# Storing the finished rows of an encoder layer from ScalarE's queue instead of SyncE's

### What is the reference?

```python
x = x + mix @ w_out                      # gated recurrence and differential attention
x = x + cross_attention(rms_norm(x), rms_norm(mem))
x = x + hier_moe(rms_norm(x), ...)       # every token goes to 2 of 32 experts
# inside hier_moe, the last step: out[token] += ys[slot] * slot_w[slot]
y = rms_norm(x) * g_final
```

### What does the change do?

The loop of stores is taken out of SP's program, which now goes from the last load to its final wait. The same ten stores are issued in ACT's program: behind the norm of tile t stands the store of tile t - 1, and the last tile's store follows the loop. Nothing else is altered; the transfers have the same size, source and target.

```diff
@@ block.sync
                 for t in range(NT):
                     for c in range(2):
                         sp.dma_start(y_of(t, c), y_rows[c * T + t * P:c * T + (t + 1) * P, :]).then_inc(y_in[t], 16)
-                for t in range(NT):
-                    sp.wait_ge(end_done, t + 1)
-                    sp.dma_start(rows_of(outputs, t // 2, t % 2), y_of(t, 0)).then_inc(end_stored, 16)
                 sp.wait_ge(end_stored, 16 * NT)
@@ block.scalar
                 done.then_inc(diag_done, 1)
+
+                def store_out(t):
+                    act.wait_ge(end_done, t + 1)
+                    act.dma_start(rows_of(outputs, t // 2, t % 2), y_of(t, 0)).then_inc(end_stored, 16)
+
                 for t in range(NT):
                     n = NT + t
...
                     act.drain()
                     act.activation(rstd[:, n:n + 1], rstd[:, n:n + 1], ACT.Exp, scale=-0.5).then_inc(end_rstd_done, 1)
+                    if t:
+                        store_out(t - 1)
+                store_out(NT - 1)
```

### Where does the old version spend its time?

One profiled execution on the slowest core, in us unless ns is written; L12 is line 12 of the kernel. 1 busy time (PEld: TensorE's weight loads), 2 busy tenths in 40 slices (PEclk: granted clock), 3 DMA queues, 4 the chain that ended last, 5 costly groups with the idle time before them and its releaser, 6 DMA issues.

```text
span 1994.2 us, 33163 instructions
## 1 busy us (share of the span) xinstructions
PE 1905.7 (96%) x11584; PEld 1579.7 (79%) x11584; DVE 1470.9 (74%) x2097; ACT 1225.4 (61%) x1962; POOL 283.6 (14%) x390
## 2 busy tenths in 40 slices
PE   7989999997999899999998999999999999999994
PEld 6868888886888676778887888887888888888882
DVE  5447766777999688777311455578999999999985
ACT  6452577417998698653222333227888888888873
POOL 0220012210000121111000000000222222222210
PEclk9999999998999999999999999989999999999997
DMA  6493334677665631344234322438999999999998
GB/s 202 164 315 120 106 120 145 222 257 222 203 201 181 222 121 62 112 146 145 98 124 161 117 102 90 155 134 293 377 378 389 388 380 378 382 389 379 397 368 329
DMA packets 183961, 452.53 MB, mean 227 GB/s; under 512 B 21088, under 2 KB 105440, under 8 KB 157984
## 3 DMA queue, kind: packets, MB, share of 16 engines
q1 hardware_dynamic: 150448, 346.44, 48.4%
q0 software_dynamic: 33392, 104.50, 14.2%
HBM read 364.88 MB, written 99.61 MB: 233 GB/s over the span
## 4 chain that ended last, share of the span: by engine, by line
PE 43%; ACT 7%; issue 7%; DVE 6%; DVEq 1%; DMA 1%; SPq 1%; ACTq 1%; POOLq 0%
PE cross_ot_ps L113 4%; PE cross_out_ps L113 3%; PE cross_out_ps L115 3%; PE cross_out_ps L114 3%; PE cross_ot_ps L115 3%; PE cross_ot_ps L114 3%; PE amq_banks L113 3%; PE amq_banks L115 3%; PE amq_banks L114 3%; ACT w_w_low L2804 3%; PE amq_banks L2281 2%; PE amq_banks L2262 2%; ACT w_w_high L2804 2%; DVE w_w_low L3037 2%; PE cross_ot_ps L3216 2%
## 5 line engine op out<-in xcount | busy, mean ns | idle before, releaser
L113 PE MATMUL cross_ot_ps<-w_w_high,cross_o_high 128*128 128x512 f32 x528 | 213.5, 404 | 3.9 <-DVE w_w_low L3037 2.1
L115 PE MATMUL cross_ot_ps<-w_w_high,cross_o_low 128*128 128x512 f32 x528 | 207.1, 392 | 0.0
L3037 DVE TENSOR_TENSOR cross_low_up<-cross_raw_up,w_w_high 128x2048 fp32r<-128x2048 f32 x66 | 148.3, 2288 | 9.7 <-ACT w_w_high L2804 9.6
L3037 DVE TENSOR_TENSOR w_w_low<-cross_raw_gate,w_w_high 128x2048 fp32r<-128x2048 f32 x68 | 152.3, 2279 | 0.0
L3037 DVE TENSOR_TENSOR cross_low_down<-cross_raw_down,w_w_low 128x2048 fp32r<-128x2048 f32 x64 | 143.5, 2282 | 0.0
L2804 ACT ACTIVATE w_w_high<-cross_raw_gate 128x2048 fp32r<-128x2048 f32 x68 | 126.2, 1908 | 0.0
L113 PEld LDWEIGHTS cross_ot_ps<-w_w_high,cross_o_high 128*128 128x128 f32 x528 | 99.9, 189 | 29.0 <-DVE w_w_low L3037 6.9
L2804 ACT ACTIVATE w_w_high<-cross_raw_up 128x2048 fp32r<-128x2048 f32 x66 | 122.5, 1907 | 0.3 <-issue 0.3
L2804 ACT ACTIVATE w_w_low<-cross_raw_down 128x2048 fp32r<-128x2048 f32 x64 | 119.0, 1914 | 0.0
L115 PEld LDWEIGHTS cross_ot_ps<-w_w_high,cross_o_low 128*128 128x128 f32 x528 | 99.7, 189 | 21.5
L114 PE MATMUL cross_ot_ps<-w_w_low,cross_o_high 128*128 128x512 f32 x264 | 104.1, 394 | 0.0
(11 more groups left out here) (547 smaller groups left out, 5469.6 us busy)
## 6 DMA issues: line engine op xcount, KB each, us to landing
cross_raw_gate<-in_w_gate_dram SPq DMA_DIRECT2D x66, 1024.0 KB, 7.6
cross_raw_up<-in_w_up_dram SPq DMA_DIRECT2D x66, 1024.0 KB, 9.2
cross_raw_down<-in_w_down_dram SPq DMA_DIRECT2D x64, 1024.0 KB, 8.8
front_pair_raw<-in_w_in_dram SPq DMA_DIRECT2D x9, 1024.0 KB, 7.0
cross_y_kept<-y_rows SPq DMA_DIRECT2D x16, 512.0 KB, 9.6
front_raw<-in_w_in_dram SPq DMA_DIRECT2D x10, 512.0 KB, 5.3
k_t<-front_staged POOLq DMA_DIRECT2D x20, 256.0 KB, 2.6
lf_t<-front_staged_lf POOLq DMA_DIRECT2D x20, 256.0 KB, 2.9
```

Source lines behind the costliest of these rows:

```text
L113: pe.matmul(out, lhs[0], rhs[0], start=first, stop=False)
L115: return pe.matmul(out, lhs[1], rhs[0], start=False, stop=last)
L3037: dve.tensor_tensor(w_low[s][:, cols], raw[s][:, cols], w_high[s][:, cols].bitcast(F32), ALU.subtract).then_inc(w_low_done[s], 1)
```

### How long did it take before?

| what | value |
|---|---|
| median of 3 runs (lowest to highest) | 1995.02 us (1994.83 to 1995.24) |
| the profiled execution's own time | 1995.95 us |
| its span, first to last instruction | 1994.2 us |
| share of the span: PE, DVE, ACT, POOL busy | 96%, 74%, 61%, 14% |
| data moved | 452.53 MB, mean 227 GB/s |
| loads `cross_y_kept<-y_rows` and `cross_y_kept_rest<-y_rows` | 16 and 4 of 512 KB, median 9.6 and 16.6 us from issue to landing |
| stores `out_dram<-cross_y_kept` and `out_dram<-cross_y_kept_rest` | 8 and 2 of 512 KB, median 11.2 and 3.5 us from issue to landing |

### Faster or slower?

Run time stayed within half a per cent, up by 0.20%.

The changed kernel takes 1999.56 us (median of 18 runs, 1997.11 to 2003.38) against 1995.23 us for the kernel before beside it (median of 18, 1992.37 to 2000.76). The ratio is 1.0020, with a 95% interval of 1.0014 to 1.0026: slower by 2.8 to 5.2 us, by 4.0 us at the middle. The runs scatter by several us, most of it from before the last stage: over the 13 traces of this document the stage begins anywhere from 1951.2 to 1956.6 us. In the first pair it begins 3.5 us sooner in the changed kernel, though nothing before it was edited. I therefore compare the stage by itself, from the start of the first sum on VectorE to the end of the last scaling. It is 1988.71 - 1954.70 = 34.0 us before and 1990.72 - 1951.22 = 39.5 us changed. A time "into the stage" counts from that start.

The account below looks back on a forecast made before the run. The prediction took tile 7's loads, with 0.47 us of slack, to bound the last stage's end: 4.7 us of delay less 0.5 of slack gives 4.2, so 1995.02 + 4.2 = 1999.2 us, range 1995.0 to 2001.5.

Parts of the forecast that it names:

- What ends last, and who waits for loads: Last stage: the end is DVE's last scaling plus one store; PE, not DVE, waits for loads, for tiles 5 and 7.
- y7: Tile 7's loads in the last stage, which PE waits for until 74.0; said to have only 0.47 us of slack.
- Stores get ahead of y7, 1.24 us each: Last stage's DMA queues: 3.8 stores served ahead of tile 7's loads, each delaying them 1.24 us, to 78.7.
- a store's data start about 1.1 us behind its issue: Early stores beside queued loads: store 2's data start at about 66.0, so tile 5's loads land 1.9 us later.
- y5: Tile 5's loads in the last stage, which PE waits for until 68.9; forecast to land 1.9 us later, at 70.8.
- land within 4 to 7 us: Sign in the changed profile: stores issued on ACT's queue land within 4 to 7 us and not 17.
- I take 0, and keep 1.7 us as a rival: TensorE's clock after pausing for tile 5's loads: 1.7 us of lost work falls on tile 5, hidden, so 0.
- the clock falls on tile 7: Rival: a pause over 2.5 us ahead of tile 7 makes norm 7 1.7 us later; +5.9, 2000.9 us, chance 0.12.
- The stores served early save nothing at the end: End of the span: the store backlog was already gone before the last store, which landed in 3.2 us; gain nothing.
- The rival of stalls: ACT stalls about 1 us on several store issues, delaying norms 7 and 9; +5.5 to 6.5, 2001.0 us, chance 0.08.
- As full as before until about 88: Sign in the changed profile: the DMA engines stay as full as before until about 88 in the last stage.
- the stores do not get ahead: Rival: the loads keep their order ahead of ACT's stores, so the end stays; +0, 1995.0 us, chance 0.20.

Follow-up runs that it names:

- e5_order: Kernel before, all stores on SyncE, with the loads of tiles 8 and 9 issued ahead of tile 7's; stage 40.3 us, ratio 1.0035.
- e4_two: Changed kernel with only stores 0 and 1 on ScalarE, the rest on SyncE behind all loads; stage 36.1 us, ratio 1.0010 to the kernel before.
- e9_first_four: Changed kernel with only stores 0 to 3 on ScalarE, the rest on SyncE behind all loads; stage 37.2 us, ratio 1.0034 to the kernel before.
- the repeats: The kernel before and the changed kernel, both unaltered, traced a second time; not timed, stages 34.0 us and 38.1 us.
- e1_hold: Changed kernel with no store issued on ScalarE until norm 6 is done, then stores 0 to 5 at once; stage 41.0 us, ratio 1.0017 to before.
- r_after: The changed kernel, unaltered, traced a second time; not timed, stage 38.1 us.
- e2_turn: Changed kernel with 34 idle transposes on TensorE ahead of its wait for tile 7's loads; stage 37.5 us, ratio 1.0016 to the kernel before.
- e7_late_six: Changed kernel with stores 0 to 3 on SyncE behind all loads and 4 to 9 on ScalarE; stage 35.5 us, ratio 0.9999 to the kernel before.
- e8_warm: e7_late_six plus 84 idle transposes on TensorE before the first loads land; stage 34.1 us, ratio 0.9999 to the kernel before.

### Why was the prediction right, and where it was not?

- **What ends last, and who waits for loads: right.** Scale 7 was the place. It waits for norm 7, which waits for y7; e5_order reproduces the loss by y7's lateness alone.
- **Stores get ahead of y7, 1.24 us each: right.** I took 3.8 of them and 4.7 us; the first trace has 4.2 us (3.3 to 3.8 stores by the bytes moved), the second 2.8. e4_two gives 1.2 us for each of two.
- **The step "a store's data start about 1.1 us behind its issue", with y5 late by 1.9 us: wrong.** They started 4.0 us behind the issue of store 0, and y5 was late by 0.1 us. I took the delay from a lone store and used the scatter's 9.9 us only to take a little off. For a start beside full DMA engines the scatter was the nearer row. For the same reason the sign "land within 4 to 7 us" failed: the first four stores took 7.6 to 8.3 us.
- **The step "I take 0, and keep 1.7 us as a rival" for the clock: wrong,** and for that reason. My cover was that a slow tile 5 would end ahead of y7. With y5 in time TensorE was not slowed there but paused ahead of tile 7, for 3.83 us, and the products cost 1.8 us more. This is the rival "the clock falls on tile 7", by its mechanism and nearly its price. In e9_first_four a pause of 3.38 us left the clock at 1.00, so it is a cost of some executions and not of all.
- **The sum.** In the first trace 4.2 + 1.8 - 0.5 = 5.5 us against my 4.7 - 0.5 = 4.2. The medians differ by 4.3 us and the ratio says 4.0. That the forecast of +4.2 is so near is in part luck, from misses of opposite sign: the clock on one side, fewer stores ahead and a quicker last store on the other.
- **"The stores served early save nothing at the end": wrong by 0.6 us,** and by 1.0 us in the repeats. The last store landed in 2.6 us in both traces of the changed kernel, against 3.2 and 3.6 us. Its data began 0.7 to 0.8 us behind the issue in all four; in the kernel before single packets of SyncE's queue still moved for 0.6 us or more behind the bulk. Whose packets they were no row says.
- **ScalarE's issues: right,** 0.34 to 0.40 us, and scale 2 waits 0.77 us for norm 2 where it waited 0.39. The rival of stalls did not come true, but e1_hold shows that it was a danger, with six stores issued in a row.
- **"As full as before until about 88": wrong.** The DMA engines ran dry, at 119 GB/s in the window of 5 us, while store 6 stood behind norm 7. That cost nothing here.
- **The rival "the stores do not get ahead"** is refuted by the queue table, with half of the engines for each.

### What carries over to other kernels?

Where the DMA engines are full, a queue that holds loads first and stores behind them is an order of priority, and a good one: a store that nobody waits for, moved to a queue of its own, took half of the engines here from loads that somebody does wait for. Before giving stores their own queue, find the load with the least slack, count the stores that would be served ahead of it, and let only the later ones go: here the six stores behind that load were free (0.9999), and with the first four alone the kernel was 0.34% slower. And keep issues on a working engine apart from each other: in a row of six the later ones took up to 1.2 us each, apart 0.34 to 0.40.

### What did the runs show of the hardware that I had not expected?

- ScalarE's queue beside a full one waited 4.0 us from its first issue to its first packet, and then had half of the engines at once (51.1% against 51.4%). In r_after, e2_turn, e4_two, e7_late_six, e8_warm and e9_first_four the wait was 3.7 to 4.0 us too; in e1_hold, with the DMA engines idle at the first issue, it was under 1 us. So it belongs to the full engines and not to a queue's first use. The last store of the changed kernel lands in 2.6 us.
- Six stores of 512 KB issued in a row from ScalarE took 5.47 us of its time, the last three 1.2 us each. Seven issued in a row from GpSimd took 3.76 us.
- TensorE's clock was 0.54 on average in the products after a pause of 3.83 us. In e9_first_four they ran at full speed (1.98 us) after one of 3.38, and in r_after they were slow (3.51 us) after 2.32. The length of the pause alone does not tell it.
- With stores issued by GpSimd in the last stage, the meeting of the engines at the end of the block took 5.3 and 5.6 us and not 0.2.
